# RWKV-7 head pairs: eight projection products move from in front of the grams to between their steps

## What was changed

In front of the grams the block of 76 projection products becomes 68. Two products are put behind g2 in each of the first two groups of a pair and one in the third, ahead of the wait for VectorE's first eviction; three are put between the grams and the inverse. The products, their order among themselves and their number in a pair stay as they are.

```diff
@@ grams
                             mm = heads(cols(6 + d, n, P)[:, c - c0, :], Kc[d][:, c, :], factor(d, c))
                             if c == cs[-1]:
                                 mm.then_inc(sem("g2"), 1)
+                    fill(2 if g < 2 else 1)
                     W("m_ready", u + 2)
@@ the loop over the pairs
                 mm.then_inc(sem("v_turned"), 1)
-                fill(76)
+                fill(68)
                 W("v_taken", r + 1)
                 W("kk_max", r + 1)
                 W("factors", 8 * r + 8)
                 grams(r)
+                fill(3)
                 inverse(r)
                 fill(4)
                 scan(r)
```

## What the kernel has to compute

```python
def _rwkv7_scan(s0, r, w, k, v, kk, a):
    def step(s, inp):
        r_t, w_t, k_t, v_t, kk_t, a_t = inp
        sa = jnp.einsum('bhvk,bhk->bhv', s, -kk_t)
        s = (s * w_t[:, :, None, :] + sa[..., None] * (kk_t * a_t)[:, :, None, :]
             + v_t[..., None] * k_t[:, :, None, :])
        return s, jnp.einsum('bhvk,bhk->bhv', s, r_t)
...
    pr = h @ w_in[:, :RW_COLS]
    ph = h @ w_in[:, RW_COLS:RW_COLS + HG_COLS]
    pg = h @ w_in[:, RW_COLS + HG_COLS:]
```

## Baseline

| | |
|---|---|
| median of 3 runs | 4464.65 us (4464.39 to 4466.87) |
| the profiled execution | 4468.22 us, span 4466.5 us |
| TensorE busy | 4142.5 us, 93% of the span |
| VectorE busy | 1336.9 us, 30% |
| ScalarE busy | 476.5 us, 11% |
| mean granted TensorE clock | 0.965 of full speed |
| projection products, L544 | 3584 instructions, 1021.6 us |
| 32x32 products of the inverse, L596 | 12160 instructions, 153.7 us |

### One profiled run, no edit

The page is one execution under the profiler, slowest core; times in us unless marked ns, Lnnn a source line. Parts: engine busy times, 40 slices in busy tenths (PEclk is TensorE's granted clock), DMA queues, the critical chain, the costliest instruction groups (busy, mean ns, idle before and its releaser), DMA issues. The chain is left out here.

```text
span 4466.5 us, 99115 instructions
## 1 busy us (share of the span) xinstructions
PE 4142.5 (93%) x46257; PEld 2446.3 (55%) x46257; DVE 1336.9 (30%) x2787; ACT 476.5 (11%) x920; POOL 239.3 (5%) x522
## 2 busy tenths in 40 slices
PE   5999999999999996999999879999959999999995
PEld 2667677676767765777777645544433333333331
DVE  1133352534425242244444531111130111112112
ACT  1012121212112121001111000000010000000001
POOL 0010101101010111000000000000000000000000
PEclk7999999999999997999999989999979999999997
DMA  9211111212111122212222048861159999999996
GB/s 357 65 55 47 55 57 39 59 39 66 44 54 49 40 61 61 67 50 60 55 56 61 22 163 277 274 234 61 66 228 358 381 385 401 391 387 400 385 393 268
DMA packets 414702, 733.87 MB, mean 164 GB/s; under 512 B 16270, under 2 KB 259284, under 8 KB 391380
## 3 DMA queue, kind: packets, MB, share of 16 engines
q1 hardware_dynamic: 405364, 686.12, 42.7%
q0 software_dynamic: 8928, 41.43, 3.3%
HBM read 686.59 MB, written 40.89 MB: 163 GB/s over the span
## 5 line engine op out<-in xcount | busy, mean ns | idle before, releaser
L544 PE MATMUL psR<-hT,slot 128*128 128x320 f32 x3584 | 1021.6, 439 | 9.3 <-PEq L346 6.2
L544 PEld LDWEIGHTS psR<-hT,slot 128*128 128x128 f32 x3584 | 666.2, 190 | 282.4 <-issue 18.3
L1123 PE MATMUL psH<-hT,slot 128*128 128x320 f32 x1536 | 427.4, 436 | 18.7 <-PEq L55 18.7
L1123 PEld LDWEIGHTS psH<-hT,slot 128*128 128x128 f32 x1536 | 288.5, 190 | 135.1 <-issue 20.1
L1123 PE MATMUL psH<-hT,whg 128*128 128x320 f32 x1024 | 283.4, 433 | 0.0
L1414 PE MATMUL psM<-branches,slot 128*128 128x512 f32 x512 | 265.5, 600 | 8.2 <-PEq L55 8.2
L1123 PEld LDWEIGHTS psH<-hT,whg 128*128 128x128 f32 x1024 | 192.4, 190 | 77.1
L2008 DVE SCALAR_TENSOR_TENSOR slot<-slot,psE 128x512 f32<-128x512 f32 (+1 forms) x32 | 16.3, 551 | 587.4 <-ACT slot L1968 587.4
L596 PEld LDWEIGHTS psR<-X 32*32 32x32 f32 x12160 | 131.9, 107 | 90.4 <-issue 89.7
L918 DVE TENSOR_TENSOR X<-X,psR 128x160 f32<-128x160 f32 x128 | 41.1, 321 | 458.4 <-ACT X L807 388.0
L596 PE MATMUL psR<-X 32*32 32x32 f32 (+1 forms) x12160 | 153.7, 200 | 22.8 <-issue 14.5
(11 more groups left out here) (375 smaller groups left out, 4863.8 us busy)
## 6 DMA issues: line engine op xcount, KB each, us to landing
slot<-in_w_in SPq DMA_DIRECT2D x83, 1024.0 KB, 5.8
hT<-in_ada_w SPq DMA_DIRECT2D x64, 1024.0 KB, 8.4
hT<-in_moe_w_gate SPq DMA_DIRECT2D x48, 1024.0 KB, 20.1
branches<-in_moe_w_up SPq DMA_DIRECT2D x48, 1024.0 KB, 19.1
mergedT<-in_moe_w_gate SPq DMA_DIRECT2D x45, 1024.0 KB, 21.3
mergedT<-in_moe_w_down SPq DMA_DIRECT2D x40, 1024.0 KB, 20.1
hT<-in_moe_w_down SPq DMA_DIRECT2D x40, 1024.0 KB, 21.9
branches<-in_moe_w_down SPq DMA_DIRECT2D x40, 1024.0 KB, 23.1
```

Of the source, the lines that this page charges most:

```text
L544: mm = nc.tensor.matmul(ps[:, 2 * (n % 2) + h, 0:HALF], w[n % SLOTS][:, k, :], S["hT"][:, k, h * HALF:(h + 1) * HALF], start=(k == 0), sto ...
L1123: mm = nc.tensor.matmul(ps[:, b + h, 0:HALF], w[i][:, k, :], S["hT"][:, k, h * HALF:(h + 1) * HALF], start=(k == 0), stop=(k == KT - 1))
```

## A guess before measuring

TensorE's path, carrying the head pairs one after the other, was taken as the bound. About 21.5 us of filled waits less about 3 us of lost g2/g3 overlap gave likeliest 4446 us, range 4441 to 4455.

## Measured

About level: a run takes 0.43% less time than it did.

The changed kernel takes 4447.44 us, median of 5 runs (4442.47 to 4449.56), against 4464.65 us for the kernel before, median of 5 runs (4461.63 to 4469.80) taken with it. The ratio is 0.9957 with a 95% interval of 0.9943 to 0.9972: faster by 12.5 to 25.5 us. The profiled execution of after took 4449.56 us with a span of 4447.9 us.

The account below looks back on a forecast made before the run.

Parts of the forecast that it names:

- The wait for VectorE's eviction of g2 (into AR), before the turning products, and the wait for ScalarE's copy of the turned factors (into BK), before the inverse, are filled.: In TensorE's grams and before the inverse: moved products fill nearly all of waits of 13.9 us and 7.6 us.
- The block can spare the products; no new wait arises.: Block before the grams: last factor done at 667.8 us, grams start at 677.11, so starting 4.8 us earlier adds no wait.
- Eight products are about 4.8 us, by which the grams start earlier.: Block before the grams: four such products took 2.42 us, so removing eight starts the grams about 4.8 us earlier.
- Nearly 21.5 us of waits go, less about 3 us of lost overlap between g2 and g3: TensorE over eight head pairs: about 2.7 us of waits go per pair, less about 3 us lost overlap in all.
- The strongest way to the other side: Grams: g3 1.2 us later, its 0.75 us eviction may hold next g1; worst 12 us more, 4476.7 us; slower 0.03.

## Afterwards

### Why the prediction was right, and where its terms were off

The kernel gained because eight projection products a pair were moved from the block in front of the grams, which hides VectorE's work without them too, into waits of TensorE. In the trace, each head pair's path from one inverse to the next became 4.31 us shorter in the block and 2.05 us longer between the first gram and the inverse: 2.26 us a pair, 18.1 us for eight pairs, against 17.2 us measured on the kernel (12.5 to 25.5 us). That the filled wait is the cause, and not the shorter block, is shown by putting the same eight products behind the last level of the inverse, where TensorE waits for nothing: the block was just as short, the time from the first gram to the inverse stayed 15.19 us, and the next stage started within 0.2 us of its time before. That kernel as a whole was still 6.0 us faster than before (0.0 to 8.5 us); in its profile this lies in later stages that are the same in all these kernels, and about half of it at one place, where the profile of before waited 2.00 us for weights.

Point by point:

- *The wait for VectorE's eviction of g2 (into AR), before the turning products, and the wait for ScalarE's copy of the turned factors (into BK), before the inverse, are filled.* Right. Counted over all eight pairs they were 14.6 and 7.6 us, and both are gone. With the grams' five products alone the first went and the second stayed, with the three in front of the inverse alone it was the other way round; the two kernels gained 1.44 and 0.83 us a pair, which add up to the whole.
- *The block can spare the products; no new wait arises.* Right. The factors are ready 5.0 us ahead of the grams in the third pair, in place of 9.3.
- *Eight products are about 4.8 us, by which the grams start earlier.* Mis-sized: this was read from the four products of one level of the inverse, 2.42 us. In the block, where they follow each other, eight took 4.31 us, 0.54 us each; four in a level of the inverse, from 693.10 us to the next product's start at 695.45 us, took 0.19 us more than four times that.
- *Nearly 21.5 us of waits go, less about 3 us of lost overlap between g2 and g3, the second and third step of a group of grams.* Both terms were too small, and their errors cancelled. The waits that went are 24.4 us, because one wait for AR was outside the counted window and the waits for BK in front of g2, which the prediction did not speak of, shrank from 8.2 to 6.0 us. The cost of putting the products in between is 6.3 us: in the third pair the insertions last 1.28, 1.28, 0.73 and 1.81 us, together 5.10 us, and the same eight products took 4.31 us in the block. The 0.79 us a pair is spread evenly, 0.19 to 0.20 us for each place in which products are inserted, whether one, two, three or four of them. 24.4 - 6.3 = 18.1 us; for the five products in the grams alone and the three in front of the inverse alone the same sum fits within 0.07 us a pair. That the total came out within 2 us of the forecast is thus in part luck. In the third pair of the kernel before g3 started at 679.60 us, 0.35 us ahead of the end of g2; now the products between them start 0.07 us ahead of the end of g2, and g3 0.06 us ahead of theirs. The Trainium skill says, in TensorEngine Tiling (Array Packing), section Key Properties, that "Changing tiling mode (not just tile) drains the TensorE"; the trace agrees in that the 64x64 products and the 128x128 ones overlap less here than g2 and g3 did, with 0.19 us for going in and out. That the drain is all of the 0.19 us was not shown.
- *The strongest way to the other side: the later g3 delays its eviction and so the next group's first step, g1.* It showed, but barely: in the third pair the eviction of g3 now ends at 673.38 us and the next g1 starts at 673.43 us, 0.21 us after the start of the last turning products in place of 0.12. About 0.1 us in two places of a pair had been priced at 0.75 us each at the worst.

The 18.6 us between the two profiles' spans are made up otherwise. Up to the start of the next stage the change's profile is only 13.8 us ahead: its eight inverses last 3.2 us longer in all, two of them by about 2 us each, most of it at a lower clock (below), and 1.1 us lie in front of the first pair's block and behind the last inverse. The other 4.8 us arise later, in stages that the change does not touch, 3.9 of them at the wait for weights named above. So the sizes above are taken from the two stretches around the change, which repeat, and not from spans.

### What to carry to other kernels

Independent work should stand where its engine would wait, and more of it than fills the wait brings nothing: sixteen moved products gained 2.27 us a pair and eight gained 2.26. Fewer than eight over the same four places were not tried. The gain here is the sum of the waits that went, less a price of 0.19 to 0.20 us for each place in which 128x128 products are put between smaller ones. Before work is taken out of a block, it has to be seen what that block hides: here VectorE had 9.3 us to spare, and twice the move left 0.7 us of it.

### What the runs showed of the hardware

In most inverses TensorE pauses for "issue", a time in which the profile shows nothing that it waits for (in five of the first seven of the changed kernel, once each, 0.26 to 1.58 us), and in the third and fifth pair of its profile the clock fell behind the pause. The timeline of the changed kernel in the third pair, and then TensorE's busy time and granted clock in two stretches of its fifth pair and in the whole third inverse (columns: us, PE busy, PEclk, DMA share, GB/s):

```profile
696.90 0.37 PE L597 MATMUL psR<-X 32*32 32x32 f32 x18 [1.58 <-issue]
697.20 4.11 PE L544 MATMUL psR<-hT,slot 128*128 128x320 f32 x8
701.24 1.08 PE L597 MATMUL psR<-X 32*32 32x32 f32 x80
```

```profile
1079.09:1083.00 3.91, 3.91 (x21) 0.60 0.01 4
1084.07:1086.40 2.33, 2.33 (x16) 1.00 0.00 0
685.08:755.04 69.96, 68.38 (x1611) 0.98 0.21 60
```

Four projection products took 4.11 us in the third pair in place of 2.42. In the fifth, after a pause of 1.54 us, four took 3.91 us; the granted clock was 0.60 over them, so most of it at the lower level of 1.2 GHz, and 1.00, which is 2.4 GHz, over the next four from 1084.07 on. The Trainium skill, TensorE: Matmul & The Clock Gate, Part 1, knows two states of that clock, half and full, and a gate set by how busy the engine has lately been; a granted share between the two over a stretch that holds a change agrees with it. Each of these two inverses was about 2 us longer than before (69.96 against 67.87 us and 69.70 against 67.67 us). The length of the pause does not decide it by itself: in the kernel with only the three products in front of the inverse TensorE paused longer at the same place of the third pair, and the products behind it kept their full pace:

```profile
700.05 0.37 PE L596 MATMUL psR<-X 32*32 32x32 f32 x18 [1.65 <-issue]
700.35 2.42 PE L544 MATMUL psR<-hT,slot 128*128 128x320 f32 x8
```

With only the five products of the grams moved, TensorE paused 2.49 us in the second pair, and the granted clock was 1.00 over the 4.07 us behind it.

What makes the pauses, and when the clock follows, was not tested.
